# Expert down weights loaded from ScalarE's queue, and the slots read two splits earlier

## The diff under test

The eight down units of each expert are issued by ScalarE from its own queue, at i = 13 to 20, each after the split of unit i and for unit i + 3. They wait for the same count of VectorE's splits as before. SyncE issues the other sixteen. On VectorE `slots_of` moves from behind the split of unit 9 to ahead of the split of unit 8. TensorE's part isn't changed.

```diff
-            def moe_loads(base, off, e):
+            def moe_loads(base, off, e, down=True):
...
-                for i in range(8):
+                for i in range(8 if down else 0):
...
-            moe_loads(U_MOE, 0, 0)
+            moe_loads(U_MOE, 0, 0, False)
             with sp.Fori(1, NE) as e:
 
-                moe_loads(U_MOE + U_EXPERT, (e - 1) * U_EXPERT, e)
+                moe_loads(U_MOE + U_EXPERT, (e - 1) * U_EXPERT, e, False)
...
+            def down_load(i, base, off, e):
+
+                s, slot, _ = raw_slot(base + i)
+                flat = moe_w_down[0].rearrange("e (h p c) n -> p e h (c n)", h=2, p=P)
+                j = i - 16
+                which = slice(e, e + 1) if isinstance(e, int) else bass.ds(e, 1)
+                src = flat[:, which, j // 4, (j % 4) * UE:(j % 4 + 1) * UE].rearrange("p e n -> p (e n)")
+                act.wait_ge(lo_ready, off + (base + i - RING))
+                act.dma_start(slot, src).then_inc(raw_in[s], 16)
+
             def expert(base, off, rounds, k, k0, last):
                 for i in range(5, 29):
                     if not (last and i >= U_EXPERT):
                         split(base + i, off, rounds, LAST_PART if last and i == U_EXPERT - 1 else 0)
+                    if not k0 and 13 <= i < 21:
+                        down_load(i + 3, base, off, k)
...
             def expert(base, off, e, k, k0, last):
 
                 for i in range(5, 29):
+                    if i == 8 and not last:
+                        slots_of(k, k0 + 2)
...
-                    if i == 9 and not last:
-                        slots_of(k, k0 + 2)
```

## What the kernel has to compute

```python
def moe_swiglu(h, w_router, w_gate, w_up, w_down):
    logits = (x @ w_router).astype(jnp.float32)
    top_val, top_idx = lax.top_k(logits, TOP_K)          # 2 of 8
    gates = jax.nn.softmax(top_val, axis=-1)
    ...
    def expert_block(args):
        xb, e = args
        return (jax.nn.silu(xb @ w_gate[e]) * (xb @ w_up[e])) @ w_down[e]
    ybuf = lax.map(expert_block, (xbuf.reshape(nblocks, MOE_BLOCK, d), block_e)).reshape(cap, d)
    y = ybuf[dest] * sg[:, None].astype(x.dtype)
    return jax.ops.segment_sum(y, stok, num_segments=n).reshape(b, s, d)
```

## The kernel as it stood

| | |
|---|---|
| time, median of 3 runs | 1259.88 us (1259.52 to 1260.9) |
| the profiled execution's own time, and its span | 1259.11 us, 1257.3 us |
| busy: PE, DVE, ACT | 97%, 74%, 63% of the span |
| stretch 720 to 800 us (experts): PE, DVE, ACT busy | 79.45, 70.43, 56.52 of 80 us |
| the same stretch: granted clock, DMA share, GB/s | 1.00, 0.96, 354 |
| waits from 600 to 1250 us, ACT's split for PE | 182.0 us in 154 waits |
| the same, DVE's split for ACT's | 79.9 us in 116 waits |
| the same, PE for DVE's products | 2.8 us in 5 waits |
| raw load of w_down, issue to landing | 8.3 us (median) |

### Profiler output for the unedited kernel

One profiled execution on the slowest core, in us unless ns is written; L12 is line 12 of the kernel. 1 busy time (PEld: TensorE's weight loads), 2 busy tenths in 40 slices (PEclk: granted clock), 3 DMA queues, 4 the chain that ended last, 5 costly groups with the idle time before them and its releaser, 6 DMA issues.

```text
span 1257.3 us, 17420 instructions
## 1 busy us (share of the span) xinstructions
PE 1225.8 (97%) x7081; PEld 1107.4 (88%) x7081; DVE 936.5 (74%) x678; ACT 788.3 (63%) x628; POOL 9.6 (1%) x14
## 2 busy tenths in 40 slices
PE   7999999999999999999999999999999999999996
PEld 7999999999999988888888888888888888888885
DVE  5555545445564668888888888888888888888885
ACT  5474544343557467767777777667677767676774
POOL 0000000000000000000000000000000000000000
PEclk9999999999999999999999999999999999999998
DMA  9554665553454549999999999999999999999992
GB/s 300 188 175 134 212 213 177 174 196 114 139 180 148 208 166 362 364 350 348 367 342 348 368 352 342 376 349 337 369 355 345 368 351 348 361 354 349 354 358 82
DMA packets 110303, 355.83 MB, mean 283 GB/s; under 512 B 6448, under 2 KB 66224, under 8 KB 102064
## 3 DMA queue, kind: packets, MB, share of 16 engines
q1 hardware_dynamic: 108832, 349.92, 77.5%
q0 software_dynamic: 1424, 5.24, 1.0%
HBM read 352.52 MB, written 2.62 MB: 282 GB/s over the span
## 4 chain that ended last, share of the span: by engine, by line
PE 91%; DVE 3%; ACT 3%; issue 3%; DMA 0%; DVEq 0%; SPq 0%; ACTq 0%
PE ps L1010 86%; PE ps L1318 2%; ACT whi L365 2%; PE ps L1096 1%; DVE wlo L626 1%; PE ps L1331 0%; DVE act_b L917 0%; DMA raw<-in_w_in_dram 0%; PE ps L1248 0%; PE ps L1125 0%; ACT pT L447 0%; PE ps L1157 0%; ACT z L428 0%; DVE xs L912 0%; DVE where L884 0%
## 5 line engine op out<-in xcount | busy, mean ns | idle before, releaser
L626 DVE TENSOR_TENSOR wlo<-raw,whi 128x2816 fp32r<-128x2816 f32 (+1 forms) x246 | 733.1, 2985 | 261.0 <-ACT whi L372 150.8
L365 ACT ACTIVATE whi<-raw 128x2816 fp32r<-128x2816 f32 x195 | 498.1, 2554 | 237.0 <-PE ps L1010 237.0
L1010 PE MATMUL ps<-whi,hThi 128*128 128x468 f32 (+2 forms) x1504 | 430.9, 342 | 4.5 <-ACT z L428 2.5
L1010 PE MATMUL ps<-wlo,hThi 128*128 128x468 f32 (+2 forms) x1504 | 423.8, 337 | 0.0
L1010 PE MATMUL ps<-whi,hTlo 128*128 128x468 f32 (+2 forms) x1504 | 423.7, 337 | 0.0
L1010 PEld LDWEIGHTS ps<-whi,hThi 128*128 128x128 f32 x1504 | 283.3, 191 | 24.4 <-issue 3.1
L1010 PEld LDWEIGHTS ps<-wlo,hThi 128*128 128x128 f32 x1504 | 285.6, 190 | 19.4
L1010 PEld LDWEIGHTS ps<-whi,hTlo 128*128 128x128 f32 x1504 | 285.5, 190 | 19.2
L372 ACT ACTIVATE whi<-raw 128x2048 fp32r<-128x2048 f32 (+1 forms) x51 | 111.1, 2179 | 149.8 <-PE ps L1010 141.3
L1010 PE MATMUL ps<-whi,aThi 128*128 128x512 f32 (+1 forms) x560 | 171.6, 352 | 1.5 <-DVE aTlo L787 1.5
L1010 PE MATMUL ps<-whi,aTlo 128*128 128x512 f32 (+1 forms) x560 | 168.3, 347 | 0.0
(11 more groups left out here) (168 smaller groups left out, 519.3 us busy)
## 6 DMA issues: line engine op xcount, KB each, us to landing
raw<-in_moe_w_gate_dram SPq DMA_DIRECT2D x64, 1408.0 KB, 8.2
raw<-in_moe_w_up_dram SPq DMA_DIRECT2D x64, 1408.0 KB, 8.5
raw<-in_moe_w_down_dram SPq DMA_DIRECT2D x64, 1408.0 KB, 8.3
raw<-in_w_in_dram SPq DMA_DIRECT2D x22, 1024.0 KB, 5.4
raw<-in_dense_w_gate_dram SPq DMA_DIRECT2D x8, 1408.0 KB, 6.1
raw<-in_dense_w_up_dram SPq DMA_DIRECT2D x8, 1408.0 KB, 6.1
raw<-in_dense_w_down_dram SPq DMA_DIRECT2D x8, 1408.0 KB, 6.4
raw<-in_w_out_dram SPq DMA_DIRECT2D x8, 1024.0 KB, 5.3
```

The costliest lines, as they stand in the source:

```text
L365: nc.scalar.activation(whi[:, s, first_part:], slot[:, first_part:], ACT.Copy).then_inc(hi_ready, 1)
L626: nc.vector.tensor_tensor(wlo[:, s, start:width], slot[:, start:width], whi[:, s, start:width].bitcast(f32), ALU.subtract).then_inc(lo_rea ...
L1010: return nc.tensor.matmul(out_ap, lhsT, rhs, start=start, stop=stop)
```

## Timing with the edit

About level: a run takes 0.29% more time than it did.

The kernel takes 1261.26 us after the change (median of 20 runs) against 1257.49 us before (20 runs): a ratio of 1.0029, with a 95% interval of 1.0018 to 1.0040. It is 0.29% slower, about 3.6 us (2.3 to 5.0 us by the interval). The forecast was 1264.1 us (1260.8 to 1267.5 us).

What follows compares the result with a forecast made beforehand. The prediction took TensorE to bound the kernel where the change acts. Nearly nothing for the loads and 7 x 0.6 = 4.2 us lost for the slots led to 1264.1 us, range 1260.8 to 1267.5 us.

Steps and rivals of the forecast that it cites:

- Direction and main cause: Expert stage: slot reading waits for matmuls after unit 6, delaying the split of unit 8; slower by over 0.2%, chance 0.75.
- The first stall: TensorE waits about 0.45 us for the split of unit 8, counted inside the transposes' delay.
- The size per expert: Transposes start near 788.27 instead of 787.67: about 0.6 us lost per expert, seven experts.
- The chain's parts: VectorE waits until 779.4, slot steps take 0.88 us, splits of units 8 and 9 end near 783.35 and 786.33.
- The loads inside the expert: ScalarE's eight issues per expert, about 0.33 us each: at most 0.1 us at one split, absorbed by the next.
- The other side: Split not held up, gap before transposes goes: 3.9 us gained, 1256 us; faster by over 0.2%, chance 0.07.

Runs made afterwards that it cites:

- the loads alone: The kernel before with only the down loads moved to ScalarE's queue, slots read where they were: 1258.11 us, ratio 1.0008.
- the slots one split later: The kernel after with the slots read ahead of the split of unit 9, not unit 8: 1252.10 us, ratio 0.9959.
- the slots alone: The kernel before with only the slot reading moved ahead of the split of unit 8: 1259.64 us, ratio 1.0021.

## Looking back

### Why the prediction was right, and where its steps were off

**Direction and main cause: right.** The main cause of the 0.29% is that the reading of the slots, moved ahead of the split of unit 8, makes VectorE wait for two TensorE matmuls that come after unit 6. VectorE idles 1.94 us there in each of seven experts, its splits of units 8 and 9 and the products behind them are late, and TensorE waits for them. With this move alone the kernel took 1.0021 of the time before (1.0010 to 1.0032), and the expert's period, from one gather to the next, went from 99.13 to 99.55 us: 7 x 0.43 = 3.0 us of the 3.6. With the reading ahead of the next split, where the matmuls are long done, the period is 98.35 us and the kernel takes 0.9959 of the time before.

**The first stall is part of the delay of the transposes, and doesn't come on top: right, with its size not worked out rightly.** The prediction named a stall of 0.45 us for the split of unit 8, but the times it gave (unit 8 wanted at 783.1, split at 783.35) make 0.25 us. The trace has 0.42 us of waiting at TensorE's weight load and 0.19 us at its matmuls. From the slot matmuls to the transposes TensorE takes 0.44 us more than before: 0.31 us up to the end of unit 8, 0.13 us between there and the transposes.

**The size per expert: too high.** The step that failed is the term of 0.6 us per expert; the move alone measured 0.43 us (99.55 - 99.13), 3.0 us over seven experts and not 4.2. The chain's parts were each taken a little long: the first slot step came 0.31 us after the slot matmuls' start and not 0.35, the four steps took 0.80 us and not 0.88, and the two splits 6.01 us and not 6.05. Together that is 0.16 us, which is the difference between 0.60 and the 0.44 us measured in the trace.

**The loads inside the expert: right that they cost next to nothing, wrong in how.** With the loads alone the period is 99.18 us, 0.05 over before. The prediction had at most 0.1 us at ScalarE's tightest split, absorbed by the next. The size holds, 0.06 us (the splits of units 14 and 15 are 3.90 us apart, not 3.84), but it isn't absorbed: VectorE's splits and second products come as much later, TensorE's weight loads wait for them (0.19 us, no wait before), and TensorE loses the 0.06 us there. The prediction also said that a load would go out some 0.7 us later, since ScalarE issues it behind its own split. It doesn't: the issue (0.34 us) starts 1.66 us after the start of the split of unit 14, which takes 2.56 us, so ScalarE's queue issues while the engine is busy. SyncE had issued the same load 1.67 us after that split's start, as both wait for the same split of VectorE. Nor did the second queue bring bandwidth: 351 GB/s after and 355 with the loads alone, against 354 before, in 80 us of experts, and 8.2 us from issue to landing against 8.3. The Trainium skill says in "DMA: Bandwidth & Descriptors", section "Issuing engines are not separate DMA queues": transfers issued by ScalarE, SyncE or GpSimd run on the same 16 DMA engines, and only issue time is saved. The trace agrees in the bandwidth, and since TensorE set the pace and SyncE waited only for VectorE's splits, there was no issue time on the path to save.

**The end of the kernel: missed.** The prediction had no term for it and named no reason to leave it out. ScalarE idles 2.35 us between its last copy of the experts and the table load for the final norm, where it idled 0.20 us before, and its last scaling comes 8.46 us after the start of that copy instead of 7.65: 0.8 us. It comes with the loads in ScalarE's program: the three kernels that have them (the one after, the loads alone, the slots one split later) have a gap of 2.18 to 2.35 us there, and the two without (the one before, the slots alone) have 0.19 or 0.20 us. What fills the gap isn't shown. It lies right behind a branch over the code of a second pass, which stands in all five kernels. The Trainium skill says in "Runtime: NRT & Kernel Launch", section "Instruction fetch mechanics", that a taken branch to code outside the fetched window waits for a fetch; no run here shows such a fetch, and that the loads' added code makes the difference is a guess that wasn't tested.

**The sum.** Slots 7 x 0.43 = 3.0, loads 7 x 0.05 = 0.4, end 0.8: 4.2 us, against 3.6 us measured (2.3 to 5.0). The forecast's 4.2 us is the same number by another sum, and that is luck: 1.2 us too much for the slots made up for the 0.8 us at the end and the 0.4 us of the loads, which it left out. The forecast time, 1264.1 us, was 2.8 us above the 1261.26 measured; 2.4 us of that lie in its start, 1259.88 us, the median of three runs, where twenty runs of the same kernel gave 1257.49.

**The other side.** The way to a faster kernel that the prediction priced (no hold-up, products 0.88 us earlier, 1256 us, 3.9 us under before) is about what the reading does one split later. It gave 5.2 us, as the gap before the transposes is worth some 0.8 us of the period (99.18 to 98.35), more than the 0.55 us of idle time recorded ahead of the matmuls. Why it is worth more wasn't followed up.

### What to carry to other kernels

When a step is moved earlier on an in-order engine, look up when its input is made: put ahead of that time, it turns its wait into a wait of everything behind it, and one place later the same steps fitted into idle time and the kernel got faster. Find the idle time first (here 0.75 us between two splits, for 0.8 us of steps) and place the step there. Moving DMA issues to another queue gained nothing here, as the engine that issued them was waiting for buffers. It put code and waits into ScalarE's program: 0.06 us at its tightest split went through to TensorE, and 0.8 us came at the end of the kernel. So read the whole of that engine's timeline, its end too. And a 4 us effect in a kernel of 1260 us is within what single executions of one kernel differ by (1254.85 to 1260.9 us), so compare a period inside the trace, not two spans.

### What was not expected of the hardware

**GpSimd's gather takes three times as long beside VectorE's split.** It was 0.99 us in the kernel before, where VectorE ran the products beside it (one operand from PSUM), and 3.07 us after, where VectorE ran the split, with both operands in SBUF. In the slower cases it ends about 0.9 us after a split does: with the slots one split later the split runs from 778.10 to 781.19 us and the gather from 778.93 to 782.05. The Trainium skill says in "GPSIMD Engine Reference", section "Specifications", that GpSimd shares its SBUF interface with VectorE and contends with VectorE's instructions of two SBUF inputs; the trace agrees, with a hold of about 2 us (3.07 less 0.99), though no run tried another cause. The gather isn't on the path here: it starts beside unit 7, and TensorE transposes its rows only after unit 19, with no wait for them in the trace.

**ScalarE's queue issues a DMA beside a running activation.** The issue at 800.22 us fell inside a split of 798.56 to 801.12 us. But a wait ahead of an issue does hold what follows: ScalarE's copies of the activations waited up to 0.8 us (5.9 us in 8 waits) for the split that the down load ahead of them needed.
